# The place of the turned products among the w2 halves in the expert stage

## The diff under test

ACT and DVE take the turned product between the first and the second half of the w2 chunk. For that the w2 halves of chunk c move from the end of chunk c to the beginning of chunk c+1; the last chunk's stand behind the loop over experts. TensorE's and the loads' orders stay as they were.

```diff
+        def chunk_before(e, c):
+            return (e, c - 1) if c else (e - 1 if isinstance(e, int) else (e[0], e[1] - 1), NB - 1)
...
-            def high_weights(act, kind, e, n):
-                for h in range(2):
+            def high_weights(act, kind, e, n, halves_of=(0, 1)):
+                for h in halves_of:
...
-            def low_weights(dve, kind, e, n):
-                for h in range(2):
+            def low_weights(dve, kind, e, n, halves_of=(0, 1)):
+                for h in halves_of:
...
                             if not (first and c == 0):
+                                eb, cb = chunk_before(e, c)
+                                high_weights(act, 2, eb, cb, (0,))
                                 turned_high(e, i, c - 1)
+                                high_weights(act, 2, eb, cb, (1,))
                                 i += 1
...
-                            high_weights(act, 2, e, c)
                     front_act(act)
                     over_experts(act, body)
+                    high_weights(act, 2, E - 1, NB - 1, (0,))
                     turned_high(E - 1, NB, NB - 1)
+                    high_weights(act, 2, E - 1, NB - 1, (1,))
                     copy_y(E)
...
                             if not (first and c == 0):
+                                eb, cb = chunk_before(e, c)
+                                low_weights(dve, 2, eb, cb, (0,))
                                 turned_low(e, i, c - 1)
+                                low_weights(dve, 2, eb, cb, (1,))
                                 i += 1
...
-                            low_weights(dve, 2, e, c)
                     front_dve(dve)
                     over_experts(dve, body)
+                    low_weights(dve, 2, E - 1, NB - 1, (0,))
                     turned_low(E - 1, NB, NB - 1)
+                    low_weights(dve, 2, E - 1, NB - 1, (1,))
```

## What the kernel has to compute

```python
def swiglu(h, w1, w3, w2):
    return (jax.nn.silu(h @ w1) * (h @ w3)) @ w2

def moe_swiglu(h, router, w1, w3, w2):
    logits = (h @ router).astype(F32)
    top_v, top_i = lax.top_k(logits, TOP_K)
    gates = jax.nn.softmax(top_v, axis=-1)
    weight = jnp.sum(jax.nn.one_hot(top_i, N_EXPERTS, dtype=F32) * gates[..., None], axis=-2).astype(h.dtype)
    out = jnp.zeros_like(h)
    for e in range(N_EXPERTS):
        out = out + weight[..., e:e + 1] * swiglu(h, w1[e], w3[e], w2[e])
    return out
```

## The kernel as it stood

| | |
|---|---|
| median of three runs | 2193.56 us (2193.51 to 2196.91) |
| span of the profiled execution | 2196.3 us |
| busy, whole span: PE, DVE, ACT | 2040.0, 1394.3, 1164.8 us |
| 1300 to 1900 us: ACT waits for weights to land | 149.0 us in 164 waits |
| 1300 to 1900 us: DVE waits for high parts by ACT | 82.9 us in 134 waits |
| 1300 to 1900 us: ACT waits for the turn by PE | 1.0 us in 2 waits |

### One profiled run, no edit

How to read it: one execution, slowest core, us unless ns; L and a number is a source line. 1 busy time by engine, 2 the same in 40 slices (tenths; PEclk the granted TensorE clock), 3 DMA queues, 4 the chain that set the end, 5 groups by cost and what they waited for, 6 DMA issues and landing times. The chain is left out here.

```text
span 2196.3 us, 26857 instructions
## 1 busy us (share of the span) xinstructions
PE 2040.0 (93%) x10598; PEld 1664.0 (76%) x10598; DVE 1394.3 (63%) x1327; ACT 1164.8 (53%) x1349; POOL 204.6 (9%) x225
## 2 busy tenths in 40 slices
PE   3999998999999999989897999999999999999994
PEld 1667657998888888878576788888788878888783
DVE  3562276336522232468664888888888888888884
ACT  3221255544422222353544777777677777777673
POOL 0001014511100000008111000000000000000001
PEclk8999989999999999999897999999999999999997
DMA  8667410012374423230115999999999999999993
GB/s 299 243 233 292 167 59 18 1 44 92 118 253 147 115 77 115 77 117 20 61 56 215 350 373 372 378 382 375 349 368 379 375 355 374 377 379 368 372 350 142
DMA packets 246502, 507.12 MB, mean 231 GB/s; under 512 B 12126, under 2 KB 80919, under 8 KB 239975
## 3 DMA queue, kind: packets, MB, share of 16 engines
q1 hardware_dynamic: 242919, 491.17, 62.1%
q0 software_dynamic: 3456, 14.16, 1.7%
HBM read 485.34 MB, written 19.96 MB: 230 GB/s over the span
## 5 line engine op out<-in xcount | busy, mean ns | idle before, releaser
L136 DVE TENSOR_TENSOR arena_r<-arena,arena_r 128x2048 fp32r<-128x2048 f32 (+1 forms) x432 | 916.7, 2134 | 353.3 <-ACT arena_r L132 352.6
L132 ACT ACTIVATE arena_r<-arena 128x2048 fp32r<-128x2048 f32 (+1 forms) x432 | 768.1, 1791 | 331.7 <-DMA arena<-in_moe_w 243.1
L2710 PE MATMUL bank<-arena_r,gate_rows_r 128*128 128x512 f32 x896 | 350.5, 391 | 0.0
L141 PE MATMUL bank<-hT_r,arena_r 128*128 128x512 f32 (+3 forms) x696 | 266.0, 382 | 15.2 <-DVE arena_r L136 12.6
L2708 PE MATMUL bank<-arena_r,arena_r 128*128 128x512 f32 x672 | 267.6, 398 | 1.3 <-DVE arena_r L136 1.3
L142 PE MATMUL bank<-catT_r,arena_r 128*128 128x512 f32 (+3 forms) x696 | 263.7, 379 | 0.0
L143 PE MATMUL bank<-hT_r,arena_r 128*128 128x512 f32 (+3 forms) x696 | 263.6, 379 | 0.0
L2709 PE MATMUL bank<-arena_r,arena_r 128*128 128x512 f32 x672 | 261.9, 390 | 0.0
L2710 PEld LDWEIGHTS bank<-arena_r,gate_rows_r 128*128 128x128 f32 x896 | 168.6, 188 | 36.0
L2739 PE MATMUL bank<-arena_r,hT_r 128*128 128x512 f32 x448 | 178.5, 399 | 14.0 <-DVE catT_r L2832 13.4
L2741 PE MATMUL bank<-arena_r,catT_r 128*128 128x512 f32 x448 | 175.6, 392 | 0.0
(11 more groups left out here) (417 smaller groups left out, 2845.7 us busy)
## 6 DMA issues: line engine op xcount, KB each, us to landing
arena<-in_moe_w SPq DMA_DIRECT2D x336, 1024.0 KB, 5.9
gate_rows<-in_ada_w SPq DMA_DIRECT2D x40, 1024.0 KB, 7.6
arena<-in_ffn_w SPq DMA_DIRECT2D x44, 512.0 KB, 5.1
arena<-in_ev_w_in SPq DMA_DIRECT2D x14, 1024.0 KB, 5.5
arena<-in_ffn_w SPq DMA_DIRECT2D x11, 1024.0 KB, 4.9
arena<-in_od_w_in SPq DMA_DIRECT2D x9, 1024.0 KB, 5.4
arena<-in_ada_w SPq DMA_DIRECT2D x8, 1024.0 KB, 17.6
expert_rows_in<-ada_bias_rows SPq DMA_DIRECT2D x8, 1024.0 KB, 7.4
```

What stands on the lines that cost most here:

```text
L132: return act.activation(rounded(hi), v, ACT.Copy)
L136: return dve.tensor_tensor(rounded(v), v, rounded(hi).bitcast(F32), ALU.subtract)
L141: pe.matmul(acc, xh_, wh_, start=start, stop=False)
L2710: mm = pe.matmul(out_bank, lo, wh[:, k, :], start=False, stop=(kk == KD - 1))
```

## A guess before measuring

TensorE and DMA were taken to run near their limits together in the expert stage; 60% of 13.4 us idle time, 8 us, off 2193.56 us gives 2185.5 us, range 2176 to 2195.

## Timing with the edit

The kernel now needs 0.61% less time.

The changed kernel takes 2178.4 us (median of five runs, 2177.6 to 2184.68), against 2193.56 us in the five runs of the kernel before; the two medians lie 15.2 us apart. The ratio worked out from all these runs is 0.9939, 95% interval 0.9924 to 0.9953; that is 13.4 us (0.0061 x 2193.56), with 10.3 to 16.7 us by the interval. The profiled execution spans 2177.2 us. Of the 19.1 us between the two profiled spans, 13.0 lie in the expert stage: its products ran from 1185.1 to 2165.8 us before and run from 1179.8 to 2147.5 us now, 980.7 and 967.7 us. Most of the rest lies ahead of that stage, in code that the change leaves alone. Inside the stage TensorE's idle time fell from 23.3 to 12.4 us and its busy time from 957.75 to 955.68 us. These are one execution of each kernel, so the 13.0 us is less sure than the ratio.

The account below looks back on a forecast made before the run.

Parts of the forecast that it names:

- The main cause: Ahead of the w2 products: TensorE idles 14.0 us, 13.4 of it for DVE's subtraction, which would move about 2.2 us earlier.
- the share of the idle time that comes back: TensorE's idle time ahead of the w2 products: about 60% of 13.4 us becomes gain, 8 us.
- the upper limit: Idle time ahead of the w2 products put down to the subtraction: at most 13.4 us, 0.6% of 2193.56 us.
- jitter of arriving weights: In the expert stage, unevenly arriving weights give back some of the 13.4 us; about 60% was taken as gain.
- The chunk that the prediction worked through: Expert-stage chunk from 1398.18 us: DVE subtracts the turned product at 1404.53 for 0.69 us; w2 products start at 1405.46.
- The first half of a w2 chunk covers the second: In w2 products: second half ready some 0.7 us later, hidden behind twelve products, about 2.7 us.
- DMA can deliver 1.4% more: Expert stage, some 950 us: full gain needs about 1.4% more from DMA; a stretch with 382 GB/s shows room.
- The strongest way to slower, ACT's wait for the turn: Before ACT's second-half conversion: 0.15 us lost in each of 56 chunks, DMA unable to speed up, 2202 us; slower: chance 0.10.

## Review

### Why the prediction was right, and where its size was off

The change put the subtraction of the turned product (its low part, on DVE) ahead of the low part of the second w2 half; the forecast was 2185.5 us, 8 us less than before, and the measured time is 2178.4 us, 15.2 us below the median before and 13.4 us less by the ratio 0.9939 (0.9924 to 0.9953).

**The main cause, confirmed.** TensorE stood ahead of the w2 products for 14.0 us before and for 1.8 us after, and the expert stage shrank from 980.7 to 967.7 us. With DVE's order changed alone the idle time went to 1.6 us and the kernel to 0.9955 of the time before; with ACT's order changed alone it was 16.2 us and the kernel became 0.4% slower (mostly in the last chunk, where the stop grew from 1.4 to 5.4 us); with neither, but the lists cut at the new place, it was 15.6 us and 1.0001. So what cost time was one 2.29 us subtraction of weights standing ahead of a 0.69 us subtraction that TensorE needed sooner. DVE takes its list in order: in the trace of the kernel with ACT's order changed alone the turned product's high part was ready at 1346.87 us and DVE took it at 1351.24 us, when both halves were done. The Trainium skill says the same on its page "PSUM — Partial Sum Buffer", section "Engine vs sequencer instructions", where it calls the queues of VectorE and ScalarE strict FIFO.

**The step that was mis-sized: the share of the idle time that comes back.** The prediction took the idle time that the profile puts down to the subtraction, 13.4 us, as the upper limit, and 60% of it (8 us) as the gain, leaving the rest to jitter of arriving weights. Ahead of the w2 products no such share was lost: every stop ahead of the last chunk went, 12.0 of the 13.4 us, and the last chunk's 1.41 us stayed. That the gain by the ratio is also 13.4 us is chance, for it has other parts. By the one trace of each kernel, the stage's 13.0 us are 12.2 us less idle time ahead of the w2 products, 1.3 us less ahead of later w1 and w3 products of the stage's first chunk and 2.1 us less busy time, with some 2.5 us more idle time ahead of the first w1 products; so the idle time of one group wasn't a strict limit either. One of the stops in the kernel before (ACT, then DVE, then PE):

```profile
2079.15 1.92 ACT L132 ACTIVATE arena_r<-arena 128x2048 fp32r<-128x2048 f32 x1 [0.70 <-DMA arena<-in_moe_w]
2080.98 0.58 ACT L2778 ACTIVATE hT_r<-bank 128x512 fp32r<-128x512 f32 x1
```

```profile
2081.10 2.29 DVE L136 TENSOR_TENSOR arena_r<-arena,arena_r 128x2048 fp32r<-128x2048 f32 x1 [0.32 <-ACT arena_r L132]
2083.31 0.68 DVE L2832 TENSOR_TENSOR catT_r<-bank,hT_r 128x512 fp32r<-128x512 f32 x1
```

```profile
2084.05 0.50 PE L2739 MATMUL bank<-arena_r,hT_r 128*128 128x512 f32 x1 [2.25 <-DVE catT_r L2832]
```

Here ACT waited 0.70 us for weights ahead of the half. But it waited 0.6 to 0.7 us ahead of both halves in many chunks without a stop too, and ahead of four of the thirteen stops it waited for no weights at all; so late weights aren't shown as the reason of the stops. The new order gives the subtraction a lead of about 2.2 us, and the longest of these stops was 2.25 us. Read so, the lead covers nearly all of each stop ahead of the last chunk, and a share of 90% or more could have been taken from the kernel before. The chunk that the prediction worked through had no stop itself: its subtraction ended at 1405.22 us, and TensorE, busy with other products until then, came to the w2 products at 1405.46.

**The first half of a w2 chunk covers the second: right.** TensorE had no stop between the halves inside the loop; one of 0.39 us is left at the last chunk.

**DMA can deliver 1.4% more: right.** From 1300 to 1900 us the DMA engines moved 375 GB/s after, 371 before, and the median time from issue to landing of a weight half rose from 5.9 to 6.7 us: this fits loads that are issued earlier and stand together longer because TensorE frees the slots sooner, which was not followed further. TensorE's weight loads were busy for 488.96 us of these 600 after and 482.47 before, 1.3% more, as much as the stage became shorter (13.0 / 967.7), while the busy time of its matmuls, 588.06 to 592.47, shows 0.7%. On that the Trainium skill's page "Perfetto Trace Analysis", section "Identifying the Most-Contended Engine", says that matmul busy time is not a good measure of how close a kernel is to its roofline, since matmuls are pipelined, and names the busy share of the weight loads as one to use instead; this trace agrees.

**The strongest way to slower, ACT's wait for the turn: it came, and cost nothing in the loop.** ACT waited 35.9 us for the turn in the changed kernel and 141.5 us with the turned product ahead of both halves, which took 0.9951 of the time before; from the first w2 product to the last turn both took 929.4 us. ACT has 149.0 us of waits for weights in the 600 us from 1300 to 1900 of the kernel before; a wait in another place of the list takes from these, and the two waits together fell from 150.0 to 143.0 us.

**What was taken back, and stays open.** At the edges of the loop over experts TensorE's wait that nothing in the profile explains grew from 4.8 to 7.5 us. It was 9.2 us with DVE's order alone, 6.1 with the turned product first, 3.4 with ACT's order alone and 3.9 with neither: larger in the three kernels that are faster. In the kernel before and in the changed one, a 16 KB transfer on the DMA queue that the profile names "q8 instruction" ends 1.3 to 1.9 us ahead of the end of each of these eight stops (in the changed kernel from 1784.30 to 1785.29 us for the stop from 1783.72 to 1786.64). So TensorE may have waited there for instructions; no experiment varied it, and why the wait grew stays open.

### What to carry to other kernels

Where an engine with a fixed list prepares operands for another, put the small operation that the other engine asks for first ahead of the large one that it asks for later: 0.69 us behind 2.29 us cost 13 us here. Reorder on the engine whose turn comes last in the hand-over (here DVE, not ACT): moving the earlier stage alone gained nothing in the loop, and in the last chunk, where nothing covers a wait, it delayed the last stage by 4 us more and made the kernel 0.4% slower. Look at such an end of a list by itself, for an order that is right in the loop can be wrong there. In this case the idle time put down to one operation came back as time for every stop that the operation's lead (about 2.2 us) could cover, so compare the lead with the longest stop before taking a share off.

### What the runs showed of the hardware

A stop of TensorE of about 2 us can cost more than itself, for the granted clock can fall to half (1.2 of 2.4 GHz) behind it. After the stop of 2.25 us at 2084 us in the kernel before, its products, lines of the timeline, and the busy times of the stretch (PE, PEld, DVE, ACT, POOL, then the granted clock, DMA share and GB/s):

```profile
2084.62 0.39 PE L2741 MATMUL bank<-arena_r,catT_r 128*128 128x512 f32 x1
...
2085.46 0.63 PE L2741 MATMUL bank<-arena_r,catT_r 128*128 128x512 f32 x1
2085.89 0.63 PE L2739 MATMUL bank<-arena_r,hT_r 128*128 128x512 f32 x1
...
2088.96 0.40 PE L2741 MATMUL bank<-arena_r,catT_r 128*128 128x512 f32 x1
```

```profile
2085.00:2088.50 3.50, 3.50 (x11) 2.68 (x10) 3.27 (x2) 2.75 (x2) 0.00 (x0) 0.52 0.42 158
```

From 2085.46 to 2085.89 they follow each other by 0.43 us, against 0.23 us at full clock; eight products from 2085.08 to 2088.45 took 3.4 us instead of 1.8, so the stop of 2.25 us cost some 3.8. In the new kernel the same fall follows a stop of 2.02 us at the loop's edge at 1539 us. It isn't sure to come, and the length of the stop alone doesn't decide it. In the kernel before, stops of 1.95 us (ending at 1216.30 us) and of 1.80 us (at 1553.57) left the clock at its upper level, and so did one of 2.92 us in the changed kernel, after which its products follow each other by 0.23 us:

```profile
1786.64 0.50 PE L2712 MATMUL bank<-arena_r 128*128 128x512 f32 x1 [2.92 <-issue]
...
1787.22 0.40 PE L2714 MATMUL bank<-arena_r,gate_rows_r 128*128 128x512 f32 x1
1787.45 0.40 PE L2712 MATMUL bank<-arena_r,arena_r 128*128 128x512 f32 x1
```

In the kernel with the turned product ahead of both halves, a stop of 1.80 us (ending at 1782.61 us) was followed by the fall: its products from 1783.17 us on follow each other by 0.41 to 0.43 us.
